# 64x64 chunk products with half the heads swapped between the partition halves

**Trace summary.** The page is one execution under the profiler, slowest core; times in us unless marked ns, Lnnn a source line. Parts: engine busy times, 40 slices in busy tenths (PEclk is TensorE's granted clock), DMA queues, the critical chain, the costliest instruction groups (busy, mean ns, idle before and its releaser), DMA issues.

```text
span 1958.9 us, 30727 instructions
## 1 busy us (share of the span) xinstructions
PE 1641.4 (84%) x13306; PEld 1041.2 (53%) x13306; DVE 676.9 (35%) x1148; ACT 370.8 (19%) x746; POOL 195.1 (10%) x91
## 2 busy tenths in 40 slices
PE   9999999999999998766676787999988768666664
PEld 8998977997985854222122332867854223221221
DVE  1565421564531365111111124573365211111103
ACT  1444101444201251000000011331211000000001
POOL 2331422331420000000000000000300000000000
PEclk9999999999999999888878898999999989888888
DMA  9342444351453448999999997222156999999994
GB/s 383 106 165 97 162 159 172 100 171 44 190 213 156 172 185 351 427 427 427 427 427 427 425 388 315 105 86 72 64 238 281 427 426 425 426 428 427 427 427 192
DMA packets 48231, 537.14 MB, mean 274 GB/s; under 512 B 4533, under 2 KB 12981, under 8 KB 15033
## 3 DMA queue, kind: packets, MB, share of 16 engines
q1 hardware_dynamic: 46752, 528.27, 65.9%
q10 hardware_dynamic: 1304, 6.51, 0.9%
HBM read 533.71 MB, written 1.05 MB: 273 GB/s over the span
## 4 chain that ended last, share of the span: by engine, by line
PE 59%; DMA 31%; DVE 5%; ACT 3%; issue 1%; POOL 0%; DVEq 0%; ACTq 0%; POOLq 0%
PE ps L448 47%; DMA arena<-in_moe_w_gu 23%; PE ps L460 8%; DMA arena<-in_moe_w_down 6%; PE ps L466 2%; DMA ring<-in_moe_w_gu 2%; DVE x L1539 1%; ACT arena L2421 1%; DVE arena L1528 1%; ACT arena L2425 1%; DVE arena L1533 1%; DVE arena L1539 1%; ACT L2421 0%; DVE hb L1528 0%; DVE small L1543 0%
## 5 line engine op out<-in xcount | busy, mean ns | idle before, releaser
L460 PE MATMUL ps<-arena 128*32 128x512 f32 (+1 forms) x1348 | 201.6, 680 | 86.0 <-DMA arena<-in_moe_w_gu 66.4
L448 PE MATMUL ps<-hT,ring 128*128 128x256 f32 (+2 forms) x1600 | 265.5, 326 | 0.0
L2425 ACT ACTIVATE arena<-ps 128x512 f32<-128x512 f32 (+4 forms) x152 | 92.4, 608 | 898.8 <-PE ps L460 491.5
L460 PE MATMUL ps<-ring,arena 128*32 128x512 f32 x1248 | 178.6, 703 | 89.9 <-DMA ring<-in_moe_w_gu 71.9
L448 PEld LDWEIGHTS ps<-hT,ring 128*128 128x128 f32 (+1 forms) x1600 | 236.4, 186 | 25.1 <-issue 2.1
L1528 DVE TENSOR_TENSOR arena<-arena,ps 128x256 f32<-128x256 f32 (+3 forms) x110 | 55.6, 506 | 486.5 <-ACT arena L2421 432.8
L448 PE MATMUL ps<-arena 64*64 64x64 f32 (+11 forms) x2000 | 149.7, 302 | 30.8 <-ACT arena L2714 22.3
L460 PEld LDWEIGHTS ps<-arena 128*32 128x32 f32 (+1 forms) x1348 | 48.8, 124 | 221.6 <-DMA arena<-in_moe_w_gu 98.2
L460 PEld LDWEIGHTS ps<-ring,arena 128*32 128x32 f32 x1248 | 38.2, 120 | 205.2 <-DMA ring<-in_moe_w_gu 102.1
L448 PEld LDWEIGHTS ps<-arena 64*64 64x64 f32 (+4 forms) x2000 | 92.2, 150 | 86.4 <-ACT arena L2714 49.5
L448 PE MATMUL ps<-arena,ring 128*128 128x256 f32 (+2 forms) x928 | 129.6, 315 | 2.8 <-ACT hT L2425 1.4
(11 more groups left out here) (205 smaller groups left out, 1824.5 us busy)
## 6 DMA issues: line engine op xcount, KB each, us to landing
arena<-in_moe_w_gu SPq DMA_DIRECT2D x57, 2048.0 KB, 40.9
ring<-in_moe_w_gu SPq DMA_DIRECT2D x49, 2048.0 KB, 41.2
ring<-in_moe_w_down SPq DMA_DIRECT2D x35, 2048.0 KB, 41.3
arena<-in_moe_w_down SPq DMA_DIRECT2D x29, 2048.0 KB, 40.7
extra<-in_moe_w_gu SPq DMA_DIRECT2D x22, 2048.0 KB, 41.5
ring<-in_w_merge SPq DMA_DIRECT2D x16, 2048.0 KB, 8.3
ring<-in_w_in SPq DMA_DIRECT2D x9, 2048.0 KB, 7.3
ring<-in_attn_w_qkv SPq DMA_DIRECT2D x6, 2048.0 KB, 7.7
```

The costliest lines, as they stand in the source:

```text
L448: i = t.matmul(o, l, r, start=first, stop=last, skip_group_check=True)
L460: i = t.matmul(o, l, r, start=first, stop=last, skip_group_check=True)
L2425: s.activation(o, a, ACT.Copy).then_inc(*act.one(name))
```

**Timings so far.**

- median of 3 executions: 1961.77 us (1960.61 to 1964.33)
- the profiled execution: span: 1958.9 us
- TensorE matmul busy, whole span: 1641.4 us (84%), 13,306 records
- VectorE / ScalarE / GpSimd busy: 676.9 / 370.8 / 195.1 us
- stretch 1340 to 1418 us: PE / DVE / ACT / POOL busy: 71.55 / 27.25 / 21.37 / 17.94 us of 78.0
- the same stretch: matmul records, granted clock, DMA share: 2,470, 1.00, 0.18
- 1424 to 1476 us: PE busy, DMA share: 44.58 us of 52.0, 0.54
- 1476 to 1958 us (experts): PE busy, granted clock, DMA share: 330.75 us of 482.0, 0.87, 0.93
- instruction queue q8, whole span: 115 packets, 1.88 MB

**Reference program.**

```python
def wkv7_scan(r, decay, k, v, a_vec, b_vec):   # 16 heads, 64 x 64 state each
    def step(state, inp):
        r_t, w_t, k_t, v_t, a_t, b_t = inp
        sa = jnp.einsum('bhij,bhj->bhi', state, a_t)
        state = (state * w_t[:, :, None, :] + sa[..., None] * b_t[:, :, None, :]
                 + v_t[..., None] * k_t[:, :, None, :])
        return state, jnp.einsum('bhij,bhj->bhi', state, r_t)
    ...
    _, ys = lax.scan(step, jnp.zeros((B, H, N, N), jnp.float32), xs)
```

**Patch.** For half of the heads a matrix is now kept with its two chunks exchanged between the partition halves. `blk_in` finds a head's block in such a layout. A matmul whose operands lie on partitions 64c and whose result goes to the other half uses the quadrant (c, 1-c), so successive records alternate over all four quadrants. Since operand and result of a step may have to lie on the same half, four steps (`both_ways`: "pw1", "inv1", "R3", "Q") write one half of the heads to both halves, with 48 matmuls where 32 were. A third product "Nh" per block gives the matrix in the unswapped layout. The transposes to token order ("ktok", "atok", "btok") are no longer 8 transposes of 128x128 but 32 products with the 64x64 identity. The sequence of the steps of both blocks on TensorE, VectorE and ScalarE is rearranged with it, and VectorE and ScalarE get further half-width operations for the second copies.

The core of the diff:

```diff
...
+def blk_in(matrix, c, u):
+    lo, hi, turned = matrix
+    return blk_of(hi, c ^ turned, u - 8) if u > 7 else blk_of(lo, c, u)
...
-        def pair(i, n, lhs, rhs):
+        def pair(i, n, lhs, rhs, turned=0):
             name = f"rw{i} {n}"
             p = tile(name, (dve, name + " out"))
-            mm([(blk_of(p, c, 8 * a + k), lhs[64 * a:64 * a + 64, k, i * P + 64 * c:i * P + 64 * c + 64],
+            mm([(blk_of(p, c ^ (turned * a), 8 * a + k), lhs[64 * a:64 * a + 64, k, i * P + 64 * c:i * P + 64 * c + 64],
                  rhs[64 * a:64 * a + 64, k, i * P + 64 * c:i * P + 64 * c + 64], True, True)
                 for k in range(KT) for c in range(2) for a in range(2)], name)
-        def quads(i, n, lhs, rhs, out, order=None):
-            name = f"rw{i} {n}"
+        def crossed(i, n, lhs, rhs, out):
+            name, d = f"rw{i} {n}", B[i]
             p = tile(name, (out, name + " out"))
-            lat, rat, oat = order or (lambda u: u,) * 3
-            mm([(blk_of(p, c, oat(u)), blk_of(lhs, c, lat(u)), blk_of(rhs, c, rat(u)), True, True)
-                for u in range(16) for c in range(2)], name)
-        def summed(left, n, step):
-            for i in range(NT):
-                if step > 1:
-                    t.wait_ge(*dve(f"rw{i} {n}{step - 1} out"))
-                quads(i, f"{n}{step}", B[i][left], B[i]["X" if step > 1 else "Y"], dve)
+            lhs, rhs = d[lhs], d[rhs]
+            to = 1 - lhs[2]
+            mm([(blk_of(p, c ^ (to if u > 7 else 0), u), blk_in(lhs, c, u), blk_in(rhs, c, u), True, True)
+                for k in range(8) for u in (k, 8 + k) for c in range(2)], name)
+        def both_ways(i, n, lhs, rhs, out, p2, to):
+            name, d = f"rw{i} {n}", B[i]
+            p = tile(name, (out, name + " out"))
+            lhs, rhs = d[lhs], d[rhs]
+            lst = []
+            for k in range(8):
+                lst += [(blk_of(p, c ^ (to if u > 7 else 0), u), blk_in(lhs, c, u), blk_in(rhs, c, u), True, True)
+                        for u in (k, 8 + k) for c in range(2)]
+                lst += [(blk_of(p2, c ^ (1 - to), k), blk_in(lhs, c, 8 + k), blk_in(rhs, c, 8 + k), True, True) for c in range(2)]
+            mm(lst, name)
...
-            mm([(blk_of(p, c, u), blk_of(B[i]["Y"], c, u), tab["i64"][64 * c:64 * c + 64, :], True, True) for u in range(16) for c in range(2)], name)
-        def tokens(i, n, src):
+            mm([(blk_of(p, c ^ (u > 7), u), blk_in(d["Y^0"], c, u), tab["i64"][64 * c:64 * c + 64, :], True, True)
+                for k in range(8) for u in (k, 8 + k) for c in range(2)], name)
+        def tokens(i, n, src, to=0):
             name = f"rw{i} {n}"
             p = tile(name, (act, name))
-            tr([(p[:, k * P:(k + 1) * P], src[:, k, i * P:(i + 1) * P], idn) for k in range(KT)], name)
+            mm([(blk_of(p, c ^ (to * (u % 2)), at_(u)), src[64 * (u % 2):64 * (u % 2) + 64, u // 2, i * P + 64 * c:i * P + 64 * c + 64],
+                 tab["i64"][64 * (u % 2):64 * (u % 2) + 64, :], True, True) for k in range(8) for u in (2 * k, 2 * k + 1) for c in range(2)], name)
...
-            pair(i, "N", r.bT, r.aa)
-            pair(i, "D", r.aa, r.bT)
+            pair(i, "N", r.bT, r.aa, 1)
+            pair(i, "D", r.aa, r.bT, 1)
         values(1)
+        for i in range(NT):
+            pair(i, "Nh", r.bT, r.aa)
         p = tile("rw bonT", (dve, "rw bonT"))
         t.wait_ge(*dve("rw bon"))
         tr([(p[:, (2 * i + f) * P:(2 * i + f + 1) * P], r.xx[:, 4 + f, i * P:(i + 1) * P], idn) for i in range(NT) for f in range(2)], "rw bonT")
         for i in range(NT):
             t.wait_ge(*dve(f"rw{i} D out"))
-            quads(i, "sq n", B[i]["d"], B[i]["n"], act)
-            quads(i, "sq d", B[i]["n"], B[i]["d"], act)
+            crossed(i, "sq n", "d0", "n0", act)
+            crossed(i, "sq d", "n0", "d0", act)
         for i in range(NT):
             pair(i, "ak", r.kT, r.aa)
         for i in range(NT):
+            p2 = tile(f"rw{i} twice", (dve, f"rw{i} inv1 b"), (act, f"rw{i} pw1 b"))
             t.wait_ge(*act(f"rw{i} sq d out"))
+            both_ways(i, "pw1", "n2", "d2", act, p2[:, 512:1024], 1)
             t.wait_ge(*pool(f"rw{i} Y"))
-            quads(i, "inv1", B[i]["d"], B[i]["Y"], dve)
-            quads(i, "pw1", B[i]["n"], B[i]["d"], act)
+            both_ways(i, "inv1", "d2", "Y^0", dve, p2[:, 0:512], 1)
...
+            crossed(i, "R1", "c^1", "Y^1", dve)
+        pair(0, "rb", r.bT, r.rT)
+        for i in range(NT):
+            t.wait_ge(*dve(f"rw{i} R1 out"))
+            crossed(i, "R2", "c^0", "X^0", dve)
+            if i == 0:
+                pair(1, "rb", r.bT, r.rT)
+        pair(0, "rk", r.kT, r.rT)
+        for i in range(NT):
+            p2 = tile(f"rw{i} R3b", (dve, f"rw{i} R3 b"))
+            t.wait_ge(*dve(f"rw{i} R2 out"))
+            both_ways(i, "R3", "c^1", "X^1", dve, p2[:, 0:512], 0)
+            if i == 0:
+                pair(1, "rk", r.kT, r.rT)
...
+        tokens(1, "ktok", r.kT)
+        for i in range(NT):
+            p2 = tile(f"rw{i} Qb", (act, f"rw{i} Q b"))
             t.wait_ge(*act(f"rw{i} X0 out"))
-            quads(i, "Q", B[i]["Dm"], B[i]["X"], act)
-        for i in range(NT):
-            t.wait_ge(*act(f"rw{i} Q out"))
-        summed("n", "P", 1)
-        for i in range(NT):
-            tokens(i, "btok", r.bT)
-        summed("n", "P", 2)
-        summed("n", "P", 3)
+            both_ways(i, "Q", "Dm^1", "X^1", act, p2[:, 0:512], 1)
+            tokens(i, "atok", r.aa, 1)
+        for i in range(NT):
+            t.wait_ge(*act(f"rw{i} Q b"))
+            t.wait_ge(*dve(f"rw{i} R3 b"))
+            crossed(i, "P1", "c^0", "Y^0", dve)
+        tokens(0, "btok", r.bT)
+        for i in range(NT):
+            t.wait_ge(*dve(f"rw{i} P1 out"))
+            crossed(i, "P2", "c^1", "X^1", dve)
+        tokens(1, "btok", r.bT)
+        for i in range(NT):
+            t.wait_ge(*dve(f"rw{i} P2 out"))
+            crossed(i, "P3", "c^0", "X^0", dve)
...
+        def add_other(i, n, y, p2):
+            tt(y, y, p2, ADD, f"rw{i} {n} b")
         for i in range(NT):
             masked(i, "N", ("n", "m16"), ("Dm", "mof"))
             masked(i, "D", ("d", "n16"))
+        for i in range(NT):
+            masked(i, "Nh", ("Y", "m16"))
...
+        def other(i, n, p2):
+            cp(B[i]["c"], p2, f"rw{i} {n} b")
         for i in range(NT):
             s.wait_ge(*pe(f"rw{i} sq d"))
-            s.wait_ge(*m.pool(f"rw{i} Y"))
-            out(i, "sq n", B[i]["n"])
+            out(i, "sq n", B[i]["X"])
             out(i, "sq d", B[i]["d"])
         for i in range(NT):
+            s.wait_ge(*pe(f"rw{i} inv1"))
             out(i, "pw1", B[i]["d"])
+            other(i, "pw1", ps(f"rw{i} twice")[:, 512:1024])
...
-                g.wait_ge(*dve(f"rw{i} n"))
+                g.wait_ge(*dve(f"rw{i} Y"))
                 g.wait_ge(*pool.all())
-                g.tensor_tensor(u3(d["Y"]), u3(d["n"]), bc(m.tab["i64"].unsqueeze(1), [P, 16, 64]), ADD).then_inc(*pool.one(f"rw{i} Y"))
+                g.tensor_tensor(u3(d["Y"]), u3(d["Y"]), bc(m.tab["i64"].unsqueeze(1), [P, 16, 64]), ADD).then_inc(*pool.one())
+                g.wait_ge(*pe(f"rw{i} sq d"))
+                g.wait_ge(*pool.all())
+                g.tensor_tensor(u3(d["Ya"]), u3(d["Ya"]), bc(m.tab["i64"].unsqueeze(1), [P, 8, 64]), ADD).then_inc(*pool.one(f"rw{i} Y"))
...
```

More of the change, by code:

```diff
@@ L1338, in turned, with solved @@
+        def solved(i, n, rhs, out, before, after):
+            name, d = f"rw{i} {n}", B[i]
+            p = tile(name, (out, name + ("" if n == "W" else " out")))
+            mm([(blk_of(p, c ^ (after * (u % 2)), at_(u)), before(c, at_(u)),
+                 blk_of(rhs, c ^ ((1 - after) * (u % 2)), u if after else at_(u)), True, True)
+                for k in range(8) for u in (2 * k, 2 * k + 1) for c in range(2)], name)
         def turned(i, n):
-            name = f"rw{i} {n}"
+            name, d = f"rw{i} {n}", B[i]
@@ L1371, in rwkv @@
             t.wait_ge(*dve(f"rw{i} ak out"))
-            quads(i, "mv", B[i]["ak"], r.vt[:, i, :], act, (at_, lambda u: u, lambda u: u))
+            solved(i, "mv", r.vt[:, i, :], act, lambda c, b: blk_of(B[i]["ak"], c, b), 1)
         for i in range(NT):
-            t.wait_ge(*act(f"rw{i} pw1 out"))
+            t.wait_ge(*act(f"rw{i} pw1 b"))
             t.wait_ge(*dve(f"rw{i} inv1 out"))
-        summed("d", "R", 1)
+            crossed(i, "R1", "c^1", "Y^1", dve)
+        pair(0, "rb", r.bT, r.rT)
         for i in range(NT):
-            pair(i, "rb", r.bT, r.rT)
-        summed("d", "R", 2)
-        for i in range(NT):
-            pair(i, "rk", r.kT, r.rT)
-        summed("d", "R", 3)
+            t.wait_ge(*dve(f"rw{i} R1 out"))
[3 more added lines that the diff above has]
+        pair(0, "rk", r.kT, r.rT)
+        for i in range(NT):
+            p2 = tile(f"rw{i} R3b", (dve, f"rw{i} R3 b"))
[3 more added lines that the diff above has]
```

(96 more changed lines are left out.)

**After the run.** Slower: a run takes 1.1% more time than it did.

| | before | changed |
|---|---|---|
| median | 1963.05 us (4 runs) | 1983.14 us (4 runs) |
| ratio | | 1.0108, 95% interval 1.0087 to 1.0129 |
| span of the profiled execution | 1958.9 us | 1981.5 us |
| matmul records | 13,306 | 14,026 |

The kernel is 21 us slower (1.08% of 1,963 us; 17 to 25 us); the medians themselves differ by 20.1 us. Forecast were 1975 us, 13 us more than before: the direction and the range held, the size was too small by 8 us.

A forecast was written before the change was run, and what follows sets the result against it. TensorE was taken as bound by its instruction supply: 768 new records at 20.8 to 23.3 us, less 5.7 us, up to 4.0 us and about 1 us, leave 10 to 17 us more. Forecast 1975 us, range 1961 to 1984.

The forecast's parts named there:

- The supply is the bound, and quicker records bring little.: Around the change TensorE is bound by instruction supply, 27.1 to 30.4 ns a record; about 1,920 faster records save up to 4.0 us.
- Added records cost their supply.: Each added record must be fetched, however short its work: 768 new less 48 old, 15.1 to 17.6 us more.
- 768 new records: "Nh" adds 128, four two-way products for two blocks 256, transposes grow from 48 to 384: 20.8 to 23.3 us.
- 5.7 us for the old transposes: The 48 old transpose records, which the change replaces, took 5.7 us, taken off the cost of the new ones.
- up to 4 us and 1 us: Taken off: up to 4.0 us where supply at 27.1 ns beats 29.2 ns on 1,920 records, about 1 us waiting for ScalarE.
- The three credits: Deductions from the new records' cost: 5.7 us old transposes, up to 4.0 us faster supply, about 1 us ScalarE waiting.
- VectorE and ScalarE have room for their extra halves.: The added half-width operations on VectorE and ScalarE fit into those engines' room; no time was added for them.
- The other side: Idling only a passing shortage, supply keeps up at about 20 ns: about 1954 us; faster by over 0.2% had chance 0.13.

**Why the prediction was right in its direction and 8 us short.**

**Main cause.** The stretch of 64x64 products is bound by how fast TensorE's instructions arrive: one packet of 256 instructions, 128 matmul records and their 128 weight loads, mostly each 3.4 to 4.0 us. That is 27 to 31 ns for a record, just what a record took in two quadrants (29 ns). The change brought the records to 16.5 ns, which the supply can't feed, and added 720 of them, which it must. TensorE's busy time in the stretch fell by 9.8 us, its idling for want of instructions rose from 7.5 to 35.5 us, and the stretch grew by 20.7 us, from 113.8 to 134.5 us.

Point by point:

- *The supply is the bound, and quicker records bring little.* Right. With the four quadrants alone, no record added, TensorE was busy 23.8 us less and the kernel only 4 us faster (ratio 0.998). With the alternation undone in nearly all products of the changed kernel and all records kept, the ratio to the kernel before was 1.0126 against 1.0108, with intervals that overlap, and the stretch 1.3 us shorter: no loss that could be told from noise.
- *Added records cost their supply.* Right in kind. Putting four of the six token-order steps back as 128x128 transposes took 224 records away at equal array time, and 8 us of the 21 us went. The stretch was 9.2 us shorter, of which 2.3 us had been gained before the first transpose; the other 6.9 us are 31 ns for each record.
- *768 new records at 27.1 to 30.4 ns, less 5.7 us for the old transposes, less up to 4 us and 1 us: 10 to 17 us.* This is the step that failed: the sum priced the records by their own supply and held nothing for what comes with them. The stretch grew by 20.7 us although the four quadrants by themselves shorten it by 7.1 us, so the net 720 records and what came with them cost 27.8 us, 39 ns each. The records at 29 to 30 ns are 21 us of that. The three credits together, all time in which the array and not the supply was the limit, were at most 10.7 us; the four quadrants alone gained 7.1 us in the stretch. So 21 less 7 is 14 us, what had been forecast; these terms together were sized fairly, and 6.7 us of the stretch's 20.7 us had no term. As the stretches are of one execution each and vary by some 2 us, so does this figure.
- *"VectorE and ScalarE have room for their extra halves."* This is a term put at nothing, and the part of the missing 6.7 us for which the runs give a cause. The two engines had room in busy time, but each second copy also takes one of the four PSUM tiles, and TensorE waits until it is emptied. In the changed kernel the chain of waits has this (1359 to 1376 us):

```profile
1359.82 1.51 issue
1361.33 0.60 PE ps L454 x15
...
1362.01 1.23 DVE ring L1574
1363.26 0.70 DVE ring L1574
...
1364.21 6.36 PE ps L454 x186
...
1370.65 1.23 DVE ring L1574
1371.90 0.70 DVE ring L1574
1372.60 0.09 issue
1372.69 1.81 PE ps L454 x107
1374.50 1.99 issue
```

  Three groups of 128 records took 15.16 us here, from 1361.33 to 1376.49 us, where the five behind them took 3.70 us each: 4.1 us more. The same instructions in the kernel with the transposes back took 13.70 us, so 1.5 us of that can come and go. With the second copies left out, 256 records and their waits, the stretch shrank by 11.8 us. Of these, 1.1 to 1.6 us had been gained where the first copies would begin, 1.1 us fall on the group with the weight transfer (next point), and the records explain 7.4 to 7.8 us; 1.3 to 2.2 us are left for what the copies cost beyond their records. With a product moved into the wait, the wait vanished and the three groups were 3.5 us quicker, but the stretch gained only 1.5 us: idling under "issue" took its place. So the waits for the copies explain 1.3 to 2.2 us, an estimate from single executions, which the kernel times of these two runs, with intervals of some 4 us and more to either side, neither confirm nor exclude.
- *Not in the forecast:* one group in the changed kernel took 7.30 us, from 1394.98 to 1402.28 us, while a 2 MB weight transfer held the DMA engines at 0.82. In the kernel before the same transfer met a group with 128x128 transposes in it, and it took 6.1 us, of which TensorE worked 5.5 us: the wait was hidden. That would be about 1 us of the missing 7. But such a group took 5.9 to 7.8 us in the variants of the changed kernel, 6.1 us with the transposes back and 6.2 us without the second copies, so the transposes in it aren't what decides. It is read from the traces; moving the transfer wasn't tried.
- *What stays open* is the rest, some 3 to 4 us of the stretch. The 19 groups of the changed kernel outside the waits and the transfer came 3.70 us apart on average, nine groups with the four quadrants alone 3.53 us apart. Over the 19 groups that would be some 3 us, an estimate, and no run shows what sets that figure. The missing 7 us is thus named in parts, not settled to the microsecond.

The Trainium skill, "TensorEngine Tiling (Array Packing)", section "PSUM Bottleneck", warns that emptying PSUM may become the limit once tiling has made TensorE quicker. The trace agrees in a small way, with 3.6 us of waits for VectorE; here the instruction supply, with 35.5 us, came first.

*The other side, about 1954 us if the supply could keep up:* it was refuted. The idling wasn't a passing shortage: with the four quadrants alone there is a stop after each of nine groups in a row, and with the token-order steps alone made into products the kernel before became 11 us slower.

**What to carry to other kernels.**

Before making small matmuls faster, divide a stretch by its records: if TensorE idles under "issue" and the gaps return after equal numbers of instructions, the number of instructions is the cost, and quadrants and order help little (4 us of 1,960 here). Then only fewer, larger instructions pay: eight 128x128 transposes beat 32 small products of the same array time by 0.9 us (5.1 us for six such steps in the kernel before) to 1.7 us (6.9 us for four in the changed one). And a wait of an engine whose instructions are short may cost less than its length: here 3.2 us less waiting for VectorE came with 3.4 us more idling under "issue".

**What the runs showed of the hardware.**

- TensorE's instructions came in packets of 16 KB, mostly one in 3.4 to 4.0 us, that is 256 instructions at 13 to 16 ns each; under a 2 MB weight transfer one took 5.9 to 7.8 us.
- 64x64 fp32 records took 29 ns each in two quadrants (128 in 3.73 us) and 16.5 ns each when they alternated over four (127 in 2.09 us).
- Behind the 2.3 us wait for VectorE the granted clock, windows view of the changed kernel, was 0.57 over 6.5 us, near the lower of the two levels (1.2 of 2.4 GHz), and 1.00 in the next 6 us. Behind the 5.1 us of idling it was 0.50, the lower level, for 4 us:

```profile
1364.00:1370.50 6.50, 6.29 (x203) 6.32 (x207) 0.00 (x0) 0.00 (x0) 0.00 (x0) 0.57 0.02 5
1370.50:1376.50 6.00, 3.10 (x175) 2.78 (x167) 1.91 (x2) 3.67 (x4) 0.00 (x0) 1.00 0.26 71
...
1402.00:1406.00 4.00, 3.69 (x127) 3.50 (x128) 0.00 (x0) 2.05 (x2) 0.00 (x0) 0.50 0.05 16
```

  The stops of 1.0 to 1.8 us between the groups didn't do this: from 1376.49 to 1394.98 us the clock stayed at 1.00 through them. And since the supply was the limit, records at the lower clock cost little: 127 of them in 3.69 us, as long as a packet takes to come.
